# A projection quarter moved between the turns of the probabilities in an attention loop

### What does this kernel compute?

```
s_all = concat([q @ k_window + bias, q @ k_ctx]);  p = softmax(s_all);  o_na = p @ v   # 8 heads x 64
a = softmax(q1 @ k1) - lam * softmax(q2 @ k2);     o_df = rms_norm(a @ v) * g          # 4 heads x 128
x = layer_norm(ALPHA * x + g1 * (concat([o_na, o_df]) @ w_out))
f = sum over 16 experts of (silu(x_e @ w_gate) * (x_e @ w_up)) @ w_down   # tokens chosen per expert
y = layer_norm(ALPHA * x + g2 * f)
```

### What was edited?

On TensorE, the projection quarter of a step stands between the second and the third turn instead of behind the fourth. On ACT, the copy of the third turn follows all four exponentials instead of standing between them, and the near half's rounding moves from the end of its step to a place behind the first copy. On VectorE, the split of the near half moves from the start of the next step into the step of the rounding, behind the scaling of the heads. The work itself is the same.

```diff
                     turn_p(k - 1, 0)
                     turn_p(k - 1, 1)
-                    turn_p(k - 1, 2)
-                    weigh_near(k - 1)
-                    turn_p(k - 1, 3)
                     if due("half 1, first", k) is not None:
                         project(due("half 1, first", k), 1, range(HALF_K))
...
                     if due("half 0, rest", k) is not None:
                         project(due("half 0, rest", k), 0, range(HALF_K, KT))
+                    turn_p(k - 1, 2)
+                    weigh_near(k - 1)
+                    turn_p(k - 1, 3)
                     if due("turn x", k) is not None:
                         turn_norm(due("turn x", k))
...
                     copy_p(k - 1, 0)
+                    if due("turn o", k) is not None:
+                        round_near(due("turn o", k), range(HALF_K))
                     copy_p(k - 1, 1)
                     if now:
                         exp(eng, k, 0)
                         exp(eng, k, 2)
-                    copy_p(k - 1, 2)
-                    if now:
                         exp(eng, k, 1)
                         exp(eng, k, 3)
+                    copy_p(k - 1, 2)
                     copy_p(k - 1, 3)
...
                         if s:
                             eng.wait_ge(half_ready, 2 * s)
-                        round_near(s, range(HALF_K))
                         use = turn_no["o", s, 1]
...
                 for k in range(GROUPS + 1, STEPS):
-                    if due("turn o", k - 1) is not None:
-                        split_near(due("turn o", k - 1), range(HALF_K))
                     combine(k - 1)
...
                     if due("turn o", k) is not None:
                         scale_heads(due("turn o", k))
+                        split_near(due("turn o", k), range(HALF_K))
```

### Where does the old version spend its time?

The page is one execution under the profiler, slowest core; times in us unless marked ns, Lnnn a source line. Parts: engine busy times, 40 slices in busy tenths (PEclk is TensorE's granted clock), DMA queues, the critical chain, the costliest instruction groups (busy, mean ns, idle before and its releaser), DMA issues.

```text
span 1794.1 us, 37458 instructions
## 1 busy us (share of the span) xinstructions
PE 1740.6 (97%) x15331; PEld 721.2 (40%) x15331; DVE 1115.3 (62%) x3405; ACT 611.0 (34%) x1319; POOL 110.9 (6%) x138
## 2 busy tenths in 40 slices
PE   8999899978999999999999999999999999999997
PEld 6999766652233333333333333333333333333332
DVE  3977877765846465564647474747374655656467
ACT  4322567743233222232323232222322222323234
POOL 0000132213000000000000000000000000000000
PEclk8999999998999999999999999999999999999998
DMA  9755421166999999999999999999999999999995
GB/s 382 277 186 200 149 99 60 60 277 261 424 407 425 407 425 410 425 408 426 408 421 413 411 423 410 425 408 425 411 425 409 426 408 425 404 426 409 423 407 236
DMA packets 103227, 639.68 MB, mean 357 GB/s; under 512 B 12752, under 2 KB 20816, under 8 KB 30224
## 3 DMA queue, kind: packets, MB, share of 16 engines
q1 hardware_dynamic: 97568, 620.02, 84.1%
q0 software_dynamic: 5056, 17.22, 3.5%
q10 hardware_dynamic: 432, 0.03, 0.0%
HBM read 620.14 MB, written 14.20 MB: 354 GB/s over the span
## 4 chain that ended last, share of the span: by engine, by line
PE 75%; DVE 0%; issue 0%; POOLq 0%; ACT 0%; DVEq 0%
PE ps L1807 50%; PE ps L1823 25%; DVE place L2004 0%; DVE place L2000 0%; DVE place L1996 0%; POOLq L1741 0%; PE ps L1790 0%; DVE place L2010 0%; DVE place L1992 0%; ACT place L1843 0%; DVEq L1741 0%; DVE place L2002 0%; DVE place L2007 0%; DVE place L1988 0%; POOLq L1780 0%
## 5 line engine op out<-in xcount | busy, mean ns | idle before, releaser
L1807 PE MATMUL ps<-place 128*32 128x512 f32 x4808 | 524.3, 594 | 0.3 <-ACT place L1843 0.3
L1933 DVE STREAM_TRANSPOSE place<-place 32x64 f32<-32x64 f32 x2112 | 495.4, 235 | 27.2
L1807 PE MATMUL ps<-ring,place 128*32 128x512 f32 x3528 | 384.0, 592 | 0.0
L1807 PEld LDWEIGHTS ps<-place 128*32 128x32 f32 x4808 | 156.2, 110 | 362.0 <-issue 360.6
L1920 DVE TENSOR_TENSOR place<-ps,place 96x512 f32<-96x512 f32 (+1 forms) x176 | 120.8, 686 | 251.8 <-ACT place L1853 232.7
L1851 ACT ACTIVATE place<-ps 64x512 f32<-64x512 f32 x176 | 104.4, 593 | 485.2 <-PE ps L1807 485.1
L1823 PE MATMUL ps<-place 128*32 128x512 f32 x2424 | 263.7, 592 | 0.0
L1807 PEld LDWEIGHTS ps<-ring,place 128*32 128x32 f32 x3528 | 114.4, 110 | 264.1 <-issue 263.7
L1823 PE MATMUL ps<-ring,place 128*32 128x512 f32 x1800 | 196.6, 592 | 0.0
L1950 DVE TENSOR_TENSOR place<-ps,place 64x512 f32<-64x512 f32 x15 | 10.2, 682 | 248.5 <-ACT place L1883 248.5
L1823 PEld LDWEIGHTS ps<-place 128*32 128x32 f32 x2424 | 78.8, 110 | 181.3 <-issue 181.3
(11 more groups left out here) (249 smaller groups left out, 1427.8 us busy)
## 6 DMA issues: line engine op xcount, KB each, us to landing
place<-in_w_exp SPq DMA_DIRECT2D x304, 1024.0 KB
ring<-in_w_exp SPq DMA_DIRECT2D x224, 1024.0 KB, 21.0
ring<-in_w_late SPq DMA_DIRECT2D x16, 1024.0 KB, 10.0
ring<-in_w_in SPq DMA_DIRECT2D x12, 1024.0 KB, 5.6
ring<-in_w_ada SPq DMA_DIRECT2D x8, 1024.0 KB, 13.0
ring<-in_w_out SPq DMA_DIRECT2D x4, 1024.0 KB, 5.3
place<-in_near_bias SPq DMA_DIRECT2D x16, 256.0 KB, 3.4
place<-in_xT SPq DMA_DIRECT2D x4, 640.0 KB, 14.1
```

The costliest lines, as they stand in the source:

```text
L1807: mm = eng.matmul((up_side(Q) if side else up_main(Q))[quad(q)], X[:, e % 2, half * HALF_K + k, quad(g)], w[:, k * 512:(k + 1) * 512], sta ...
L1933: ins = eng.transpose(hT[quad(q), b * FPC:(b + 1) * FPC, quad(g)], hid[quad(g), Q % 2, 2 * q * QUAD:2 * (q + 1) * QUAD])
```

### How fast was the old version?

| | whole span | 212 to 362 us: the loop |
|---|---|---|
| TensorE busy | 1740.6 us (97%) | 22.67 to 24.49 us of each 25 us from 225 to 350 us |
| VectorE busy | 1115.3 us (62%) | 17.51 to 19.95 us of each 25 us |
| ACT busy | 611.0 us (34%) | 15.83 to 19.92 us of each 25 us |
| exponentials of the loop | | first at 211.8 us, last at 355.1 us |
| chain that ended last | TensorE 75%, the experts' matmuls | |

### What did the forecast say?

TensorE was taken to pace the loop from step 9, VectorE and ACT only the first few steps. Terms of +6.6, +3.6, -2.4 and about -2.5 us sum to about +5.3 us: 1800.8 us, range 1795.0 to 1805.0.

### What happened to the run time?

Slower: a run takes 0.58% more time than it did.

The changed kernel takes 1805.63 us (median of 5 runs, 1803.7 to 1807.68) against 1795.46 us (1795.39 to 1796.14): a ratio of 1.0058, 95% interval 1.0047 to 1.0069, so 10.2 us slower. The direction was forecast, the size was not: the forecast was 1800.8 us, at most 1805.0.

The account below looks back on a forecast made before the run.

Parts of the forecast that it names:

- The step on the six bank reads: Steps 9 to 19, odd: quarter waits for VectorE's bank read; +1.45 us in 9, 13, 17, +0.75 in 11, 15, 19: +6.6 us.
- some six copies of the fourth turn: ACT's copy of the fourth turn, last before the weighing, exposed in some six steps at 0.6 us each: +3.6 us.
- a credit of 2.5 us for steps 5 to 8: Steps 5 to 8, where exponentials and splits were said to pace: about -2.5 us from the new orders.
- The forecast's strongest other case: VectorE reads the bank before the first two turns end, nothing exposed: about 1787 us; faster by over 0.2% given 0.12.
- the holes: TensorE's 0.34 us wait before the third turn, filled by the quarter in seven steps without a bank read: -2.4 us.

### Why was the prediction right on the direction and wrong on the size?

**The main cause.** The change puts each projection quarter ahead of the third turn of the probabilities, the weighing of the window heads (near weighing) and the fourth turn. In six of sixteen steps the quarter's first matmul needs a PSUM bank that VectorE reads in the same step, behind the maxima. The 1.45 us of work (293.16 to 294.61 us in step 13 of the kernel before) that used to pass during this read now stands behind the wait. TensorE waited 10.0 us in six steps for this read, against 1.1 us before, and the six steps grew from 58.04 to 67.02 us. With the quarter put back behind the fourth turn in these six steps alone the kernel took 1793.46 us; with the quarter left ahead and only VectorE's read moved ahead of the maxima it took 1793.07 us. The kernel before took 1794.95 us beside them. Either of the two takes the whole loss away.

**The step on the six bank reads was right, its sum in part by luck.** The forecast gave the six reads +6.6 us: the 1.45 us of work in each, less 0.7 us in every second one for an earlier read. It gave 0.6 us to each of some six copies of the fourth turn that nothing hides any more. The trace shows six such copies, four of them in the six steps, so +9.0 us was forecast there and +8.98 us measured. But the four copies cost 1.7 us (0.47, 0.47, 0.36 and 0.36), not 2.4, and what is left for the reads is 7.3 us, not 6.6: two errors of 0.7 us cancel. The split moved a step sooner did let VectorE read about 0.7 us sooner in step 11, as forecast: the read began 4.38 us after the start of the scores before (274.88 - 270.50) and 3.66 us after (277.80 - 274.14).

**The step that failed: a credit of 2.5 us for steps 5 to 8.** The forecast took VectorE's waits for the exponentials (8.1 us) and for ACT's rounding (12.0 us) as time that the first steps wait for, and took about 2.5 us off. Most of these waits are not in the first steps: in the kernel before only the following fall into steps 5 to 8 (215 to 252 us), 4.2 us for the exponentials (L1460, the combine) and 2.4 us for the rounding (L1588, the split). The others stand in later steps, where the forecast itself had TensorE set the pace. A bracket is the idle time of VectorE just before.

```profile
222.37 0.18 DVE L1460 RECIPROCAL place<-place 128x4 f32<-128x4 f32 x1 [1.10 <-ACT probabilities L326]
...
232.92 0.69 DVE L1588 TENSOR_TENSOR place<-place 128x512 fp32r<-128x512 f32 x1 [2.40 <-ACT place L1338]
...
241.10 0.18 DVE L1460 RECIPROCAL place<-place 128x4 f32<-128x4 f32 x1 [0.64 <-ACT probabilities L326]
249.19 0.18 DVE L1460 RECIPROCAL place<-place 128x4 f32<-128x4 f32 x1 [2.50 <-ACT probabilities L326]
```

And those that are there were not on the path. TensorE ends step 5 with a wait of 2.54 us for ACT's copy of the fourth turn, and this copy is last on ACT in either order: swapping it with others ahead of it moves nothing. With ACT's and VectorE's new orders alone the kernel took 1794.85 us beside 1794.95 us of the kernel before, ratio 1.0003 (0.9994 to 1.0013). The forecast's strongest other case, no exposed read and 8 us of such waits saved, came to 1787 us; with VectorE's read moved ahead of the maxima no read is exposed, and the kernel took 1793.07 us. What was overlooked is that the turn of the attention output in step 6 writes the bank that the third turn's copy has to clear. With that copy behind all exponentials this turn's wait rose from 0.40 to 1.90 us, while the 0.89 us that the weighing behind it waited are gone. TensorE's timeline of the changed kernel (L1177 is the weighing of the differential heads, L300 the scores, L1149 the turn of the attention output):

```profile
222.06 2.34 PE L1177 MATMUL ps<-place 128*128 128x128 f32 x10 [2.54 <-ACT place L1333]
224.33 1.23 PE L300 MATMUL ps<-place 64*128 64x256 f32 x4
...
232.08 0.70 PE L1149 MATMUL ps<-place 128*128 128x128 f32 x4 [1.90 <-ACT place L1333]
232.58 2.34 PE L1177 MATMUL ps<-place 128*128 128x128 f32 x10
234.86 1.21 PE L300 MATMUL ps<-place 64*128 64x256 f32 x4
```

Behind each of the two waits the same weighing takes 2.34 us instead of 1.38, at the lower granted clock (last section). Steps 5 and 6 came out 1.7 us longer in this trace where 2.5 us less were credited: 4.2 of the 5.7 us by which the loop of this trace passed the forecast (11.0 us longer, not 5.3). The 2.5 us are shown to be wrong; how much of the 1.7 us is the change's is open: the new orders of ACT and VectorE alone have the same wait, and there steps 5 and 6 lost 0.2 us (18.75 against 18.57 us).

**A smaller miss: the holes.** A net gain of 1.2 us was forecast for the seven other steps with a quarter (0.34 us of hole removed in each, a copy exposed in two of them); they came out 0.3 us longer: the other 1.5 of the 5.7 us. Two of the seven holes, in steps 14 and 18, were of 0.16 us. The copies in steps 7 and 8 cost 0.47 us each, less than forecast, but steps 7, 8 and 18 came out 0.44, 0.20 and 0.40 us longer: step 7 with its first scores at the lower clock (1.21 us instead of 0.70), step 18 with a wait of 0.41 us ahead of the sum of the router's logits that no term held. With the quarter moved in these steps alone, and ACT's and VectorE's orders as changed, the kernel took 1793.46 us; with no quarter moved, 1794.85 us. So the move may pay where nothing is read, and in the traces steps 10, 12, 14, 16 and 18 sum to 49.28 against 51.24 us; but the intervals of the two times overlap (0.998 to 0.9999 and 0.9994 to 1.0013 of the kernel before), and a gain in time is not shown.

**What the three parts do to each other.** TensorE's new order without the other two cost 21 us (1816.36 us, ratio 1.0124): ACT's copy of the third turn, between the exponentials, then waits 3.2 us in steps 9, 13 and 17 (4.96 us in step 11, at a lower clock) for a turn that has moved behind the quarter, and VectorE's combine waits 35.2 us in all. ACT's and VectorE's new orders, which do nothing alone, halve that.

### What carries over to other kernels?

Before work is moved forward on an engine that runs its list in order, look up what it waits for and when that is ready, measured from the start of the step: a piece that starts without a wait may do so only because the pieces ahead of it last long enough. If it must move, move its producer as well; here one read moved ahead of the maxima on VectorE was enough. A wait in the profile of an engine that does not pace the loop is no credit until it is shown to end in a wait of the engine that does.

### What did the runs show of the hardware?

TensorE's granted clock fell in the early steps, and what it cost varied from trace to trace. Busy times, granted clock (PEclk) and transfers of the changed kernel in two stretches:

```profile
core 0: us, PE busy (x) PEld busy (x) DVE busy (x) ACT busy (x) POOL busy (x), PEclk, DMA share, GB/s
222.00:225.70 3.70, 3.64 (x18) 3.25 (x20) 1.64 (x5) 3.48 (x6) 0.00 (x0) 0.54 0.97 293
232.50:235.90 3.40, 3.40 (x18) 3.00 (x18) 1.60 (x3) 1.10 (x2) 2.10 (x4) 0.50 0.08 23
```

0.50 is the lower of its two levels, 1.2 of 2.4 GHz. TensorE had stood still for 2.54 us just ahead of the first stretch and for 1.90 us ahead of the second. The trace of the kernel before shows one such stretch here (0.51 from 224.0 to 227.5 us), and with VectorE's read moved ahead of the maxima the same wait of 1.9 us in step 6 was followed by a clock of 1.00 (233 to 240 us). With TensorE's new order alone it also fell in step 11 (0.50 from 280.2 to 283.6 us), behind a wait of 2.36 us. So the wait alone does not settle it, and what does was not tried. The Trainium skill, "TensorE: Matmul & The Clock Gate", section "What's actually happening", says that the gate passes either half or all of the clock's pulses; the 0.50 and 1.00 here agree.

TensorE did not pass over the waiting quarter. In step 11 of the changed kernel ACT had copied the first two turns out by 277.54 us (276.67 + 0.87), all that the third turn waits for, yet it began at 281.50 us, behind the quarter, while TensorE stood still for 1.67 us. The Trainium skill, same page, section "The mechanism", says that matmuls start and end in program order; the starts in this trace agree, and the ends are modelled.
